# Expert weights in eight places instead of six for the first nine items, with those items written out

### What does this kernel compute?

```python
def moe(u, w_router, b_router, w_gu, b_gu, w_dn, b_dn):
    ...
    logits = jnp.dot(xt, w_router, preferred_element_type=jnp.float32) + b_router.astype(jnp.float32)
    top_logit, top_e = lax.top_k(logits, TOP_K)
    gate = jax.nn.softmax(top_logit, axis=-1)
    ...
    def expert_block(args):
        e, xs = args
        hh = jnp.dot(xs, w_gu[e]) + b_gu[e]
        glu, lin = jnp.split(hh, 2, axis=-1)
        glu = jnp.minimum(glu, SWIGLU_LIMIT)
        lin = jnp.clip(lin, -SWIGLU_LIMIT, SWIGLU_LIMIT)
        act = glu * jax.nn.sigmoid(SWIGLU_ALPHA * glu) * (lin + 1.0)
        return jnp.dot(act, w_dn[e]) + b_dn[e]
```

### What was edited?

Chunk q goes to place (q - 54) mod 8, where places 6 and 7 are the two made of `early` tiles, in two loads of 1 MB each. From chunk 8 to chunk 53 its load waits until chunk q - 8 is used. Chunks 54 to 59 go to places 0 to 5 with the same wait. Then SyncE's loop, now from item 10, waits for chunk q - 6 as before. TensorE's items 1 to 8 are written out (its loop starts at item 9), and each chunk waits for the semaphore of its place; at the end of item 8 six increments on matmuls bring the six counts of the ring to the values that the loop waits for. ScalarE's and VectorE's programs stay loops.

```diff
--- before.py
+++ after.py
@@ -16,6 +16,7 @@
 NEXP = 32
 CAP = 64
 AHEAD = 6
+UNROLLED = 9
 SMALL_LOADS = 17
 MAXROUND = T // CAP
 MAXOVER = 1024 // CAP
@@ -1384,9 +1385,34 @@
             src = w_dn[e].rearrange("(a p j) n -> a p j n", a=2, j=4)[c - 4]
             return ring[:, c, :].rearrange("p (j n) -> p j n", j=4), src
 
-        def early_part(c, k):
-
-            return early[c][k], w_gu[0].rearrange("(p k) n -> p k n", k=KD)[:, 2 * c + k, :]
+
+        def place(q):
+            return (q - 6 * UNROLLED) % 8
+
+        def halves(p):
+
+            return early[p - 6] if p >= 6 else [ring[:, p, 2048 * k:2048 * k + 2048] for k in range(2)]
+
+        def loads_before(q):
+
+            return sum(place(r) == place(q) for r in range(q))
+
+        def half_chunk(q, k):
+
+            e, c = divmod(q, 6)
+            if c < 4:
+                return halves(place(q))[k], w_gu[e].rearrange("(p k) n -> p k n", k=KD)[:, 2 * c + k, :]
+            src = w_dn[e].rearrange("(a p j) n -> a p j n", a=2, j=4)[c - 4]
+            return halves(place(q))[k].rearrange("p (j n) -> p j n", j=2), src[:, 2 * k:2 * k + 2, :]
+
+        def whole_chunk(q):
+
+            e, c = divmod(q, 6)
+            dst, src = expert_chunk(e, c)
+            p = place(q)
+            return (ring[:, p, :].rearrange("p (k n) -> p k n", k=2) if c < 4 else ring[:, p, :].rearrange("p (j n) -> p j n", j=4)), src
+
+        SHIFT = max(0, max(UNROLLED - 1 - loads_before(6 * UNROLLED + c) for c in range(6)))
 
         class LoopSteps:
 
@@ -1452,6 +1478,16 @@
             def ring_rows(c):
                 return [ring[:, c, 2048 * k:2048 * k + 2048] for k in range(2)]
 
+            def chunk_there(q):
+
+                p = place(q)
+                n = loads_before(q) + 1
+                if p >= 6:
+                    pe.wait_ge(S[f"early_in{p - 6}"], 32 * n)
+                else:
+                    pe.wait_ge(S[f"expert_in{p}"], 16 * n)
+                return halves(p)
+
             def turn_gates():
                 for t in range(NT):
                     last = pe.transpose(ps[:, 5, P * t:P * t + P], pg[:, t, :, :].rearrange("p a s -> p (a s)"), ident)
@@ -1462,11 +1498,14 @@
                     last = pe.transpose(ps[:, 4, P * j:P * j + P], act_b[:, j:j + 4 * (P - 1) + 1:4], ident)
                 last.then_inc(S["act_turned"], 1)
 
-            def down(c):
+            def down(c, rows, shift=False):
                 for j in range(4):
                     for n in range(2):
+                        at = D * (j % 2) + BANK * n
                         last = pe.matmul(ps[64 * n:64 * n + CAP, 6, :], act_t[:, j, 64 * c:64 * c + CAP],
-                                         ring[:, 4 + c, D * j + BANK * n:D * j + BANK * n + BANK], start=(c == 0 and j == 0), stop=(c == 1 and j == 3), skip_group_check=True)
+                                         rows[j // 2][:, at:at + BANK], start=(c == 0 and j == 0), stop=(c == 1 and j == 3), skip_group_check=True)
+                        if shift and 2 * j + n < 6:
+                            last.then_inc(S[f"expert_in{2 * j + n}"], 16 * SHIFT)
                 last.then_inc(S["w_used"], 1)
 
             def spread():
@@ -1488,12 +1527,7 @@
             pe.wait_ge(S["bsel"], 1)
             bias().then_inc(S["w_used"], AHEAD)
             for c in range(4):
-                if c < 2:
-                    pe.wait_ge(S[f"early_in{c}"], 32)
-                    up_and_gate(c, early[c])
-                else:
-                    pe.wait_ge(S[f"expert_in{c}"], 16)
-                    up_and_gate(c, ring_rows(c))
+                up_and_gate(c, chunk_there(c))
                 if c == 0:
                     pe.wait_ge(S["overs"], 1)
                     pe.matmul(ps[0:NEXP, 2, 0:3], con("earlier", slice(0, NEXP))[:, 0:NEXP], over[:, 0:3], start=True, stop=True).then_inc(S["before"], 1)
@@ -1520,19 +1554,16 @@
             turn_gates()
             pe.wait_ge(S["act_t"], 1)
             for c in range(2):
-                pe.wait_ge(S[f"expert_in{4 + c}"], 16)
-                down(c)
+                down(c, chunk_there(4 + c))
             pe.wait_ge(S["pgt"], 1)
 
-            total = item_count(pe)
-            with pe.Fori(1, total) as it:
+            def item(it, chunk, shift=False):
 
                 pe.wait_ge(S["xst"], it + 1)
                 pe.wait_ge(S["bsel"], it + 1)
                 bias()
                 for c in range(4):
-                    pe.wait_ge(S[f"expert_in{c}"], it * 16 + (16 if c >= 2 else 0))
-                    up_and_gate(c, ring_rows(c))
+                    up_and_gate(c, chunk(c))
 
                 pe.wait_ge(S["pick_s"], it + 2)
                 gather()
@@ -1544,9 +1575,20 @@
                 turn_gates()
                 pe.wait_ge(S["act_t"], it + 1)
                 for c in range(2):
-                    pe.wait_ge(S[f"expert_in{4 + c}"], it * 16 + 16)
-                    down(c)
+                    down(c, chunk(4 + c), shift and c == 1)
                 pe.wait_ge(S["pgt"], it + 1)
+
+            for it in range(1, UNROLLED):
+                item(it, lambda c: chunk_there(6 * it + c), it == UNROLLED - 1)
+            total = item_count(pe)
+            with pe.Fori(UNROLLED, total) as it:
+
+                def loop_chunk(c):
+                    loaded = loads_before(6 * UNROLLED + c) + 1 - UNROLLED + SHIFT
+                    pe.wait_ge(S[f"expert_in{c}"], it * 16 + 16 * loaded)
+                    return ring_rows(c)
+
+                item(it, loop_chunk)
             pe.wait_ge(S["y_sb"], total)
             pe.wait_ge(S["xst"], total + 1)
             spread().then_inc(S["all_spread"], 1)
@@ -1767,25 +1809,29 @@
             sp.wait_ge(S["stage"], 4 * 6)
             sp.dma_start(w_ple, pk_rows("w_ple_proj_2", 2)).then_inc(S["ple_in"], 16)
             sp.wait_ge(S["stage"], 4 * 7)
-            for c in range(2, 6):
-                sp.dma_start(*expert_chunk(0, c)).then_inc(S[f"expert_in{c}"], 16)
+            for q in range(4):
+                sp.dma_start(*whole_chunk(q)).then_inc(S[f"expert_in{place(q)}"], 16)
             sp.wait_ge(S["stage"], 4 * 8)
-            for c in range(2):
-                sp.dma_start(*early_part(c, 0)).then_inc(S[f"early_in{c}"], 16)
+            for q in (4, 5):
+                sp.dma_start(*half_chunk(q, 0)).then_inc(S[f"early_in{place(q) - 6}"], 16)
             sp.wait_ge(S["unit"], plan[before_experts - 1].done)
-            for c in range(2):
-                sp.dma_start(*expert_chunk(1, c)).then_inc(S[f"expert_in{c}"], 16)
+            for q in (6, 7):
+                sp.dma_start(*whole_chunk(q)).then_inc(S[f"expert_in{place(q)}"], 16)
             sp.wait_ge(S["part"], NT)
             sp.wait_ge(S["rest1"], NT)
-            sp.dma_start(*early_part(0, 1)).then_inc(S["early_in0"], 16)
+            sp.dma_start(*half_chunk(4, 1)).then_inc(S["early_in0"], 16)
             sp.wait_ge(S["logits"], 1)
-            sp.dma_start(*early_part(1, 1)).then_inc(S["early_in1"], 16)
-            for c in range(2, 6):
-                sp.wait_ge(S["w_used"], AHEAD + c + 1)
-                sp.dma_start(*expert_chunk(1, c)).then_inc(S[f"expert_in{c}"], 16)
+            sp.dma_start(*half_chunk(5, 1)).then_inc(S["early_in1"], 16)
+            for q in range(8, 6 * UNROLLED + 6):
+                sp.wait_ge(S["w_used"], AHEAD + q - 8 + 1)
+                if q < 6 * UNROLLED and place(q) >= 6:
+                    for k in range(2):
+                        sp.dma_start(*half_chunk(q, k)).then_inc(S[f"early_in{place(q) - 6}"], 16)
+                else:
+                    sp.dma_start(*whole_chunk(q)).then_inc(S[f"expert_in{place(q)}"], 16)
             sp.wait_ge(S["items"], 1)
             total = item_count(sp)
-            with sp.Fori(2, total) as it:
+            with sp.Fori(UNROLLED + 1, total) as it:
                 e = sp.value_load(wlist[0:1, 0, bass.ds(it, 1)], min_val=0, max_val=NEXP - 1)
                 for c in range(6):
 

```

### Where does the old version spend its time?

The page is one execution under the profiler, slowest core; times in us unless marked ns, Lnnn a source line. Parts: engine busy times, 40 slices in busy tenths (PEclk is TensorE's granted clock), DMA queues, the critical chain, the costliest instruction groups (busy, mean ns, idle before and its releaser), DMA issues.

```text
span 1695.6 us, 24438 instructions
## 1 busy us (share of the span) xinstructions
PE 1525.8 (90%) x10051; PEld 893.8 (53%) x10051; DVE 549.5 (32%) x935; ACT 425.3 (25%) x636; POOL 98.4 (6%) x104
## 2 busy tenths in 40 slices
PE   3997897989889878899999999999999999999996
PEld 3985896878676854434443434343333434343335
DVE  4347477456546555312111111111111211111115
ACT  4334355454333431211110111111110111111115
POOL 2004101510000020100000000000000000000000
PEclk9997999999899969899999999999999999999998
DMA  6551351045444125499999999999999999999990
GB/s 218 168 185 45 119 180 51 3 141 178 169 151 150 54 107 232 187 425 428 429 429 427 429 428 429 427 430 428 428 429 428 427 429 430 428 427 431 428 402 25
DMA packets 67828, 498.49 MB, mean 294 GB/s; under 512 B 4512, under 2 KB 6576, under 8 KB 41568
## 3 DMA queue, kind: packets, MB, share of 16 engines
q1 hardware_dynamic: 66336, 494.14, 71.3%
q0 software_dynamic: 1440, 3.60, 0.7%
HBM read 496.67 MB, written 1.05 MB: 294 GB/s over the span
## 4 chain that ended last, share of the span: by engine, by line
DMA 41%; PE 19%; DVE 2%; issue 0%; ACT 0%; SPq 0%; DVEq 0%
DMA ring<-in_w_gu_dram 41%; PE ps L1448 11%; PE ps L1468 2%; PE ps L314 2%; PE ps L1706 1%; PE ps L1476 1%; PE ps L1435 1%; PE ps L1421 0%; PE ps L1462 0%; DVE ring_r L395 0%; PE ps L1518 0%; DVE fm_r L507 0%; DVE ht L483 0%; PE ps L1441 0%; DVE xs L1730 0%
## 5 line engine op out<-in xcount | busy, mean ns | idle before, releaser
L1448 PE MATMUL ps<-ring,zb 128*64 128x512 f32 x2080 | 463.7, 595 | 43.4 <-DMA ring<-in_w_gu_dram 43.4
L1448 PEld LDWEIGHTS ps<-ring,zb 128*64 128x64 f32 x2080 | 144.8, 137 | 343.2 <-issue 247.6
L1468 PE MATMUL ps<-ring,extra 128*64 128x512 f32 x1056 | 233.9, 595 | 0.0
L1681 DVE TENSOR_SCALAR extra<-ps 128x512 f32<-128x512 f32 x33 | 22.8, 692 | 594.2 <-PE ps L1448 594.2
L395 DVE TENSOR_TENSOR ring_r<-ring,ring_r 128x4096 fp32r<-128x4096 f32 (+1 forms) x28 | 122.7, 4387 | 108.4 <-ACT ring_r L385 108.1
L314 PE MATMUL ps<-ht_r,ring_r 128*128 128x256 f32 x768 | 141.1, 286 | 9.3 <-POOLq L111 9.0
L1468 PEld LDWEIGHTS ps<-ring,extra 128*64 128x64 f32 x1056 | 73.1, 137 | 137.3 <-issue 137.3
L1576 ACT ACTIVATE extra<-extra 128x512 f32<-128x512 f32 x33 | 20.8, 631 | 476.2 <-DVE extra L1681 476.2
L385 ACT ACTIVATE ring_r<-ring 128x4096 fp32r<-128x4096 f32 (+1 forms) x32 | 115.1, 3597 | 97.8 <-DMA ring<-in_w_in_dram 59.6
L314 PEld LDWEIGHTS ps<-ht_r,ring_r 128*128 128x128 f32 x768 | 121.9, 195 | 9.8 <-DVEq L111 9.8
L1435 PEld LDWEIGHTS ps<-pick_s,fm 128*128 128x128 bf16 x1632 | 101.2, 166 | 27.5 <-issue 27.5
(11 more groups left out here) (451 smaller groups left out, 1676.8 us busy)
## 6 DMA issues: line engine op xcount, KB each, us to landing
ring<-in_w_gu_dram SPq DMA_DIRECT2D x130, 2048.0 KB, 24.7
ring<-in_w_dn_dram SPq DMA_DIRECT2D x66, 2048.0 KB, 20.7
ring<-in_w_in_dram SPq DMA_DIRECT2D x23, 2048.0 KB, 9.6
ring<-in_w_branch_a_dram SPq DMA_DIRECT2D x2, 2048.0 KB, 8.3
ring<-in_w_branch_b_dram SPq DMA_DIRECT2D x2, 2048.0 KB, 7.8
ring<-in_w_out_dram SPq DMA_DIRECT2D x2, 2048.0 KB, 9.1
ring<-in_w_o_dram SPq DMA_DIRECT2D x2, 2048.0 KB, 8.5
ring<-in_w_ple_gate_dram SPq DMA_DIRECT2D x2, 2048.0 KB, 24.7
```

What stands on the lines that cost most here:

```text
L1448: last = pe.matmul(ps[64 * (n % 2):64 * (n % 2) + CAP, 4 + n // 2, :], xst[:, k, :], rows[k % 2][:, BANK * n:BANK * n + BANK], start=False ...
L1468: last = pe.matmul(ps[64 * n:64 * n + CAP, 6, :], act_t[:, j, 64 * c:64 * c + CAP], ring[:, 4 + c, D * j + BANK * n:D * j + BANK * n + BAN ...
L1681: nc.vector.tensor_scalar(glu, ps[:, 4, :], 7.0, None, ALU.min).then_inc(S["glu"], 1)
```

### How long did it take before?

| what | value |
|---|---|
| time, median of 3 runs | 1705.94 us (1702.73 to 1706.21) |
| time of the profiled execution | 1697.42 us |
| its span | 1695.6 us |
| TensorE busy | 1525.8 us, 90% |
| DMA moved | 498.49 MB, mean 294 GB/s |
| chain that ended last | DMA 41%, TensorE 19%, rest under 3% each |
| costliest group, L1448 | 463.7 us busy, 43.4 us idle before it, ended by the weight loads |
| instruction loads, queue q8 | 40 packets, 0.66 MB |
| DMA share and rate, 700 to 710 us | 0.55, 208 GB/s |
| 710 to 720 us | 0.62, 236 GB/s |
| 730 to 740 us | 1.00, 425 GB/s |
| 900 to 1000 us | 1.01, 428 GB/s |

### What was predicted before the run?

The prediction took loading to bound the kernel, its end set by when the DMA queue became full. Two chunks gave 1705.9 - 9.8 = 1696.1 us, stated as 1696.5 us for a little instruction-load loss, range 1691 to 1703 us.

### Faster or slower?

About level: a run takes 0.42% less time than it did.

| | before | after |
|---|---|---|
| median | 1702.73 us (1696.26 to 1706.91, 13 runs) | 1694.32 us (1689.64 to 1700.74, 13 runs) |
| profiled execution | 1697.42 us | 1693.75 us |

The ratio is 0.9958, with a 95% interval of 0.9942 to 0.9975: 0.42% faster, or 7.2 us of 1702.7 (4.3 to 9.9). The "before" of this table includes runs made beside the changed kernel, so its median is lower than the 1705.94 us of three runs that stand ahead of the prediction.

A forecast was written before the change was run, and what follows sets the result against it.

The forecast's parts named there:

- The main cause of the gain: In the weight queue from item 0: chunks 8 to 11 issued at about 696 to 707 us, two chunks out of the way, 9.8 us.
- TensorE stays the limit until about item 10: TensorE's own chain in items 1 to 5 doesn't shorten; it stays the limit until the lead of loading is spent.
- That the places have to be kept: At chunk 12, forecast for one item: 0.9987 of before if places must be kept, 0.9945 if early issue alone brought the gain.
- stepping back to six places costs nothing: At the return to six places: takes nothing, loading some 12 us ahead of use where six places bear about 22.
- The way to slower: TensorE, written out, waits for code behind the full weight queue: 5 us an item over eight items, about 1725 us; slower 0.06.
- the cost of the written-out code: Instruction loads of the written-out items: taken as hidden, since TensorE has 2.1 us an item to spare; a little loss allowed.
- the forecast 718.6: After item 0's pause: chunk 4 used at about 718.6 us, when the queue goes on with chunk 12 instead of chunk 10.

### Why was the prediction right, and which term was off?

The forecast was 1696.5 us, 9.4 us less than the 1705.9 us it started from, in a range of 1691 to 1703; the median came out at 1694.32 us, 8.4 us under the 1702.73 us of the kernel before beside it, and the ratio gives 7.2 us (4.3 to 9.9). That the time itself came within 2.2 us is in part luck: the starting time, a median of three runs, lay 3.2 us above the median of thirteen, and the gain was forecast 1.0 us too large by the medians and 2.2 us by the ratio. From 1702.7 us the same sum would have given 1692.9 us.

**The main cause of the gain** is that two 2 MB chunks are loaded in a time in which the queue used to stand idle. (Each item has six chunks, numbered on from item to item, the first of item 0 being chunk 0.) The prediction took off 2 x 4.9 = 9.8 us for them. It said that TensorE stays the limit until about item 10 and the loads set the end from there; in the kernel before the chain of work that ended last holds weight loads from item 6 to the last, in the changed one from item 10. The loads keep a full queue only from the moment item 0 has used its first `w_dn` chunk, which is when the queue resumes after the pause in item 0, and whatever was loaded before that moment shortens the rest by 4.9 us a chunk. With eight places chunks 10 and 11 are loaded by then: the resumed queue begins with chunk 12, and from there to the landing of item 32's last `w_gu` chunk it took 906.9 us, where it had taken 914.6 us. With eight places and the written-out code kept, but each load waiting again until chunk q - 6 is used, the kernel took 1.0016 of the time before (0.9989 to 1.0043), so the places and the code have no gain of their own.

**That the places have to be kept** past the first loads was a step of the design rather than of the sum, and it holds. With one item in eight places instead of nine, the same four early issues are made, but chunk 12 then waits for chunk 6. That kernel ran at 0.9979 of before (0.9954 to 1.0004); its last `w_gu` chunk landed 7.7 us after that of the kernel with five such items, whose clock and start were alike.

**That stepping back to six places costs nothing** held. The prediction saw loading 12 us ahead of use there and room for about 22. With only five items in eight places, a tighter case, TensorE waited for no load until item 11, and from the queue's resumption to the landing of item 32's last `w_gu` chunk it took 904.9 us, where the 914.6 us of the kernel before, less two chunks of 4.9 us, give 904.8. The lead of 12 us itself was not measured.

**The way to slower** that the prediction feared, TensorE waiting for code behind the full weight queue, did not come: from 723 to 985 us the one wait of TensorE in the changed kernel's profile is 1.1 us, for weights.

**The term that was off is the cost of the written-out code.** The prediction took its instruction loads "as hidden", because TensorE has 2.1 us an item to spare, and allowed 0.4 us. TensorE had the time, and waited for no code. But in the end the weight queue sets the pace, not TensorE, and the queue lost 2.1 us: from its resumption to item 32's last `w_gu` landing it took 906.9 us, not 904.8. With the code written out in the old six places the same loss was 1.6 us, with 50 instruction packets of 16 KB instead of 40, where three profiles of the kernel before agree within 0.2 us. From 745 to 985 us, most of which the written-out items fill, the data queue moved 102.04 MB in the changed kernel and 102.40 MB with the code alone, where those three show 102.78 to 102.83; from 985 us on all are alike. The Trainium skill ("Runtime: NRT & Kernel Launch", Instruction fetch mechanics) says that an engine refills its instructions in blocks of 16 KiB over a DMA queue and that crossing a block is mostly hidden. The trace agrees on the size (ten packets, 0.16 MB) and on TensorE; the price appears elsewhere, on a queue that is itself the limit. So 9.8 - 2.1 = 7.7 us is what the change is worth. Profiles in which the clock behaves alike bear it out: 1699.7 and 1699.3 us of before against 1691.9 us of after, 7.4 to 7.8 us.

How the written-out code costs the queue 1.6 us is open: the bytes of ten packets at 428 GB/s are 0.4 us, so either a packet costs more than its bytes or something else in that code does, and no run parts the two. With five items in eight places and 45 packets the queue's time was only 0.1 us over the 904.8, but its bytes were still 0.3 MB, some 0.7 us, short while those items ran. A queue that resumes with chunk 12 moves some 0.2 MB more in its first 20 us than one that resumes with chunk 10; that hides 0.4 us of the loss, with nine items as with five. The share of the loads in two halves, up to 0.8 us, was not measured by itself.

**What the prediction didn't have** is the clock. The first profile of before had the full clock throughout item 0, and the profile after did not: chunk 12 was issued at 723.06 us instead of the forecast 718.6. That is why the two spans, 1695.6 and 1691.9 us, are only 3.7 us apart: 9.8 - 2.1 - 5.0 for the clock leaves 2.7, and 1 us more was gained before chunk 2's use and after the last chunk. But the change isn't needed for it. The unchanged kernel, profiled twice more, shows the same fall at the same place both times. Comparing one profile with one profile would have halved the gain. Whether the early loads make the fall more frequent is not settled by eight profiles: it came in all three with them and in two of five without.

### What carries over to other kernels?

Where a queue runs full to the end, ask when it became full and what could have been loaded before: each chunk moved ahead of that moment is worth its own transfer time, once (4.9 us here). Extra places are needed as long as the compute is behind the loads, not only for the first ones; five items in eight places gave as much here as nine (0.9944, 0.9921 to 0.9966, beside 0.9958, 0.9942 to 0.9975). And a cost counts as hidden only if the resource that sets the end hides it: a spare 2 us on TensorE says nothing of a full DMA queue.

### What did the runs show of the hardware?

In the changed kernel the granted clock of TensorE fell from 1.00 to 0.50 at about 712 us for some 10 us, although TensorE was busy 9.91 and 9.98 of the 10 us in the two windows before it, 690 to 700 and 700 to 710 us. It fell so in both later profiles of the unchanged kernel too and not in the first. The Trainium skill ("TensorE: Matmul & The Clock Gate", What's actually happening) ties the lower level to an idle stretch just before. Here the nearest stretch with much idle time lies at 680 to 690 us (busy 4.24 of 10 us), with the full clock back in between, so the trace doesn't agree with that as the sole reason, and the measurement decides. What brings the fall is not settled. It made 8 matmuls of 3.70 us take 5.79 to 5.84 us, and it delayed the weight queue by 5.0 us (19.81 us instead of 14.82 from chunk 8's issue to chunk 10's), since the next load waits for a chunk that TensorE is slow to use.

The spans of the kernel before lie in groups: 6 of 31 from 1694.6 to 1697.0 us, 17 from 1698.7 to 1702.8 us, seven from 1704.5 to 1705.5 us, and one at 1711.2 us. Those of the changed kernel lie at 1687.8 us (one of 13), from 1691.5 to 1692.7 (seven) and from 1697.5 to 1698.9 (five). The first step, some 5 us, has the size of this fall; that the fall makes it was seen only in the profiled runs. The profiles of the kernels with one and with five items in eight places, which reached chunk 8 at 701.4 and 701.3 us instead of 695.4, show that as much again can be lost in the stages before the experts.
